# Turning and routing the second token tile by halves inside the output projection, with the residual products in three places

### What is the reference?

```python
for layer in range(DEPTH):
    hn = rms_norm(h, norm_mix[layer])
    mix = even_mixer(hn, ...) if layer % 2 == 0 else conv_mixer(hn, ...)   # each ends in "@ w_out"
    h = h + mix
    h = h + hier_moe(rms_norm(h, norm_ffn[layer]), w_router_group[layer], ..., w_down[layer])

def hier_moe(h, w_rg, b_rg, w_re, b_re, w_g, w_u, w_d):
    g_prob = softmax(x2 @ w_rg + b_rg)                 # top 1 of 4 groups
    e_logits = (x2 @ w_re + b_re)[chosen group]        # top 2 of 8 experts in it
    ...
    hb = silu(xb @ w_g[e]) * (xb @ w_u[e])             # for the tokens of expert e
    y = segment_sum((hb @ w_d[e]) * row_w, row_tok)    # added back to its tokens
```

### What does the change do?

TensorE turns the first half of the second tile's columns after four of the last eight projection products, and multiplies them with the router (k = 0 to 3) before the last one; a new semaphore `row_half` tells it that these columns have been added. The other half is turned and multiplied after the projection. The sixteen-instruction group of residual products is divided: four products (first tile) before the rank products, two after them and ahead of the gather, two after the gather and ahead of expert 0. `h_free` follows the last of them. VectorE copies the turned half 0 after `choose` of the first tile.

```diff
-            def norm_turn(i, t):
+            def norm_turn(i, t, halves=(0, 1)):
                 if i == 0:
                     pe.wait_ge(hn_ready, t + 1)
+                elif halves == (0,):
+                    pe.wait_ge(row_half, i // 2 + 1)
                 else:
                     pe.wait_ge(h_ready, NT * (i - 1) + t + 1)
...
-                for kh in range(2):
+                for kh in halves:
...
-            def logits(l, t):
-                for k in range(KD):
+            def logits(l, t, ks=range(KD)):
+                for k in ks:
...
             def out_rows1(i, l, o, w_of, done):
                 for n in range(2):
                     for c in range(KD):
-                        if n == 0 and c == 4:
-                            norm_turn(i, 0)
+                        if c == 4:
+                            norm_turn(i, n, ((0, 1), (0,))[n])
+                        if n == 1 and c == KD - 1:
+                            logits(l, 1, range(4))
                         last = pe.matmul(bank[o + n][:, :], mixT[:, c, P:2 * P], w_of(c)[:, c % 4, n * 512:(n + 1) * 512],
...
-                norm_turn(i, 1)
-                logits(l, 1)
-
-            def residual_in(l, n):
-
-                for t in range(NT):
-                    for c in ((0, 1, 3), (2,))[n]:
...
-                if n == 1:
+                norm_turn(i, 1, (1,))
+                logits(l, 1, range(4, KD))
+
+            def residual_in(l, t, cs):
+
+                for c in cs:
...
+                if (t, cs[-1]) == (1, Q - 1):
                     last.then_inc(h_free, 1)
...
-                residual_in(l, 0)
+                residual_in(l, 0, (0, 1, 3))
                 pe.wait_ge(RS["gshift"], NT * l + 2)
-                residual_in(l, 1)
+                residual_in(l, 0, (2,))
                 pe.wait_ge(RS["chosen_ready"], NT * l + 2)
...
                 last.then_inc(RS["rank_done"], 1)
+                residual_in(l, 1, (0, 1))
...
                 gather(S, 0, 0)
                 gather(S, 0, 1)
+                residual_in(l, 1, (2, 3))
                 for n in range(NE):
...
                 dve.wait_ge(done, 2)
-                residual_half(i, 1, 0, banks[1])
+                residual_half(i, 1, 0, banks[1]).then_inc(row_half, 1)
                 choose(l, 0)
+                turned_half(i, 1, 0)
                 dve.wait_ge(done, 3)
                 residual_half(i, 1, 1, banks[1]).then_inc(h_ready, 1)
-                rows_turned(i, 1)
+                turned_half(i, 1, 1)
+                mean_of(i, 1)
+                root_of(i, 1)
                 choose(l, 1)
```

More of the change, by code:

```diff
@@ L212, in build @@
         ld_last = [sem(f"ld_last{f}") for f in range(4)]
+        row_half = sem("row_half")
         h_free, ld_half = sem("h_free"), sem("ld_half")
@@ L468, in logits @@
                                      w_router[:, l, k, :], start=(k == 0), stop=(k == KD - 1))
-                last.then_inc(RS["logits"], 1)
+                if KD - 1 in ks:
+                    last.then_inc(RS["logits"], 1)
             def out_rows1(i, l, o, w_of, done):
@@ L481, in out_rows1 @@
                         logits(l, 0)
-                norm_turn(i, 1)
-                logits(l, 1)
-            def residual_in(l, n):
-                for t in range(NT):
-                    for c in ((0, 1, 3), (2,))[n]:
[L489 to L495, removed]
-                if n == 1:
+                norm_turn(i, 1, (1,))
+                logits(l, 1, range(4, KD))
+            def residual_in(l, t, cs):
+                for c in cs:
+                    o = bank[4 + c][:, t * 256:(t + 1) * 256]
+                    if l == 0:
+                        last = pe.matmul(o, ident, h[:, t, c * 256:(c + 1) * 256], start=(t == 0), stop=False)
+                    else:
+                        last = pe.matmul(o.rearrange("p (q k) -> p q k", k=KD), ident,
+                                         h_k[:, t, :, 32 * c:32 * c + 32].rearrange("p k q -> p q k"),
+                                         start=(t == 0), stop=False)
+                if (t, cs[-1]) == (1, Q - 1):
                     last.then_inc(h_free, 1)
```

### What does the profiler show before the change?

One profiled execution on the slowest core, in us unless ns is written; L12 is line 12 of the kernel. 1 busy time (PEld: TensorE's weight loads), 2 busy tenths in 40 slices (PEclk: granted clock), 3 DMA queues, 4 the chain that ended last, 5 costly groups with the idle time before them and its releaser, 6 DMA issues.

```text
span 1165.9 us, 20658 instructions
## 1 busy us (share of the span) xinstructions
PE 882.5 (76%) x9324; PEld 539.2 (46%) x9324; DVE 202.5 (17%) x506; ACT 145.9 (13%) x344; POOL 65.2 (6%) x44
## 2 busy tenths in 40 slices
PE   8999998666666666667689999976666676767666
PEld 5666565333333333333378856643333333333333
DVE  7956321000000000000032224100000000000000
ACT  3444211000000000000010001100000000000001
POOL 5970000000000000000000000000000000000000
PEclk9999999888788988897899998988898888797888
DMA  9337899999999999999999514999999999999997
GB/s 350 130 146 303 355 375 423 423 422 424 423 423 421 422 423 424 422 422 423 420 425 419 220 72 185 421 421 425 422 422 424 422 422 422 422 424 422 422 422 289
DMA packets 57422, 440.07 MB, mean 377 GB/s; under 512 B 6512, under 2 KB 8560, under 8 KB 15472
## 3 DMA queue, kind: packets, MB, share of 16 engines
q1 hardware_dynamic: 57328, 438.67, 90.8%
HBM read 437.60 MB, written 1.05 MB: 376 GB/s over the span
## 4 chain that ended last, share of the span: by engine, by line
SPq 60%; PE 24%; DMA 9%; DVE 2%; issue 2%; POOLq 1%; ACT 1%; POOL 1%; DVEq 0%; ACTq 0%
SPq L317 48%; SPq L324 10%; PE psum L866 7%; DMA ring<-in_w_expert_up 6%; PE psum L538 3%; PE psum L477 2%; DMA stage<-in_w_expert_down 2%; PE psum L570 2%; PE psum L522 1%; PE psum L844 1%; PE psum L883 1%; PE psum L558 1%; DMA d_bglu<-in_d_bglu 1%; PE psum L661 1%; PE psum L709 1%
## 5 line engine op out<-in xcount | busy, mean ns | idle before, releaser
L538 PE MATMUL psum<-ring,keep 128*32 128x256 f32 x4096 | 324.2, 473 | 249.4 <-issue 131.4
L538 PEld LDWEIGHTS psum<-ring,keep 128*32 128x32 f32 x4096 | 157.0, 131 | 403.5 <-issue 212.2
L1041 DVE TENSOR_TENSOR stage<-stage,psum 128x128 f32<-128x128 f32 x64 | 18.4, 288 | 753.2 <-ACT stage L1398 753.2
L570 PE MATMUL psum<-ring,keep 128*32 128x256 f32 x1504 | 92.2, 386 | 1.3 <-ACT keep L1403 1.3
L1398 ACT ACTIVATE stage<-psum 128x128 f32<-128x128 f32 x64 | 17.7, 277 | 561.4 <-PE psum L538 561.4
L866 PE MATMUL psum<-keep,ring 128*128 128x256 f32 x384 | 83.3, 380 | 1.7 <-DVE keep L914 1.7
L866 PEld LDWEIGHTS psum<-keep,ring 128*128 128x128 f32 x384 | 73.0, 190 | 11.6 <-DVE keep L914 1.9
L558 PE MATMUL psum<-stage,keep 32*128 32x256 f32 x1024 | 76.4, 414 | 1.0 <-ACT stage L1409 1.0
L522 PEld LDWEIGHTS psum<-keep 128*128 128x128 f32 x512 | 61.3, 197 | 16.3 <-issue 16.3
L522 PE MATMUL psum<-keep 128*128 128x128 f32 x512 | 66.8, 286 | 1.3 <-DVE keep L1023 1.3
L570 PEld LDWEIGHTS psum<-ring,keep 128*32 128x32 f32 x1504 | 45.0, 111 | 41.4 <-issue 18.0
(11 more groups left out here) (217 smaller groups left out, 585.4 us busy)
## 6 DMA issues: line engine op xcount, KB each, us to landing
ring<-in_w_expert_gate SPq DMA_DIRECT2D x128, 1024.0 KB, 30.5
ring<-in_w_expert_up SPq DMA_DIRECT2D x128, 1024.0 KB, 31.5
ring<-in_w_expert_down SPq DMA_DIRECT2D x46, 2048.0 KB, 31.7
stage<-in_w_expert_down SPq DMA_DIRECT2D x14, 2048.0 KB, 31.9
ring<-in_w_in_conv SPq DMA_DIRECT2D x6, 2048.0 KB, 27.8
ring<-in_w_in_even SPq DMA_DIRECT2D x2, 2048.0 KB, 13.5
ring<-in_w_out_even SPq DMA_DIRECT2D x2, 2048.0 KB, 10.5
stage<-in_w_expert_down SPq DMA_DIRECT2D x8, 512.0 KB, 24.3
```

Source lines behind the costliest of these rows:

```text
L538: last = pe.matmul(bank[0][c * CAP:(c + 1) * CAP, 0:256], x[:, k, :], both[:, k, :, c * P:(c + 1) * P], start=(k == 0), stop=(k == KD - 1))
L570: last = pe.matmul(bank[3][c * CAP:(c + 1) * CAP, 0:256], turned[b][:, f * CAP:(f + 1) * CAP], (first if first is not None and f < 2 else ...
```

### How fast was the old version?

| | |
|---|---|
| time, median of 3 | 1170.29 us (1166.3 to 1171.56) |
| profiled execution | 1167.64 us, span 1165.9 us |
| busy share | PE 76%, weight loads 46%, DVE 17%, ACT 13%, POOL 6% |
| chain of waits, by share | queue of transfers (SPq) 60%, PE 24%, DMA 9% |
| DMA queue 1 | 438.67 MB, 90.8% of 16 engines' time; 377 GB/s mean |

### Faster or slower?

Change in run time: +0.53%.

The changed kernel takes 1175.88 us (median of 9 runs, 1174.9 to 1178.74) and the kernel before 1169.9 us (9 runs on the same chip): a ratio of 1.0053, 95% interval 1.0037 to 1.0070, or 6.2 us longer. The prediction was 1171.8 us with a range up to 1175.5 us, and it gave a loss of over 0.5% a chance of 0.06: the side was right, the size was not. The profiled execution took 1174.9 us, with a span of 1173.1 us (1165.9 us before).

The account below looks back on a forecast made before the run. Experts' weights at full transfer rate take nearly all the time, so each layer's stream restart at expert 3's first loads counts: 2.1 us lost in layer 0 less 0.3 gained in layer 1, 1.8 longer, 1171.8 us, range 1167.5 to 1175.5.

Parts of the forecast that it names:

- The halves cost about nothing: Projection and router: projection's end 1.4 us later, 1.0 us leaves the path behind; router ends 0.4 to 0.5 us later (layer 0).
- Two pairs of products leave VectorE's cover in layer 0, 1.7 us: Layer 0 residual products: 0.3 us over a wait, 0.9 us behind the gather; with the router's 0.45, expert 0 1.7 us later.
- The displaced load, priced at 0.4 us in layer 0: Load into `h`, issued behind the gather: 1 MB (2.5 us) ahead of expert 3's; layer 0's stream restarts about 2.1 us later.
- Layer 1 gains 0.3 us: Layer 1: gather 2.5 us earlier, two products (1.8 us) follow, expert 0 0.7 us earlier; pays for the load, 0.3 gained.
- The strongest way to the other side: Displaced load costs nothing, layer 1 keeps its 2.5 us, layer 0 at +1 us: 1169 us; no chance of its own given.

### Why the side was right and the size was wrong

**Main cause.** The residual products' new places make the kernel slower, through two things: the 1 MB load into the memory of `h`, which waits for the last residual product, comes too late, and expert 0 of layer 0 begins 3.0 us later. With the residual products moved alone the kernel took 1174.73 us, 1.0038 of the kernel before; with turning and routing by halves alone 1170.14 us, 0.9999. That the load is a large part is shown by two more runs. With the same work but all residual products ahead of the gather, so that the load was issued at 151.67 us instead of 156.12, the ratio fell from 1.0053 (1.0037 to 1.0070) to 1.0010 (0.9997 to 1.0024), although expert 0 began no earlier. With the load left out it was 1.0009, while the kernel before gained nothing by leaving it out (0.9998). Before, the load was issued at 146.60 us, behind the last loads that were due and ahead of a gap in the transfers; now the gap passes empty, and the load stands at the head of a stream that then runs at 420 to 424 GB/s to the end of the layer and sets its length.

**The steps that failed.** The forecast was 1.8 us longer, 2.1 lost in layer 0 and 0.3 gained in layer 1. Up to the issue of the last expert's down weights layer 0 lost 5.2 us: 3.0 until expert 0 begins, where 1.7 were forecast, and 2.2 from there, where 0.4 were. The larger miss is the price of the displaced load, the other TensorE's clock. The sum doesn't quite add up either: 1170.29 + 1.8 is 1172.1 us, not 1171.8.

**The halves cost about nothing: right.** Half a turn and half of the router's products were forecast to delay the projection's end by 1.4 us and the router's end by 0.4 to 0.5 us in layer 0. The last eight projection products with what lies between them went from 6.96 to 8.29 us (+1.33), and with the halves alone expert 0 of layer 0 began 0.44 us later. In layer 1 they were forecast to leave the router's end level; from the start of the last eight projection products it came after 11.64 us, 0.44 later than the 11.20 us of the old order in an execution whose router ran at the full clock.

**Two pairs of products leave VectorE's cover in layer 0, 1.7 us: the order right, the clock missed.** The forecast moved four residual products out of the time in which VectorE picks the experts, two of them partly into a later wait of TensorE and two behind the gather, all at the full clock. With four more products, of no use to the result, put into the 2 us in which TensorE now waits for the second tile's choice, the clock stayed at 1.00 and expert 0 began 1.34 us later than before. In the changed kernel it was 2.99 us. The forecast took 0.46 us a product and 3.81 us for the gather from a stretch at a granted clock of 1.00. Measured were 0.87 us a product for the pair ahead of the gather and 4.43 us for the gather, at 0.50 and 0.81: 0.8 + 0.6 = 1.4 us that the sum didn't have.

**The displaced load, priced at 0.4 us in layer 0 (restart 2.1 us later, expert 0 only 1.7): the mechanism right, the size far off.** The forecast let the start-up of the queue swallow nearly all of its 2.5 us. From expert 0's start to the issue of the last expert's down weights it takes 404.50 us in the changed kernel, 404.59 with the residual products moved alone and 404.53 with the idle stretch filled, all with the load issued at expert 0's start; it takes 402.27 us before, 402.16 with the halves alone and 402.39 with all residual products ahead of the gather, all with the load issued at least 4 us ahead of expert 0. So the load costs 2.1 to 2.4 us in layer 0, close to the whole of its 2.5. By bytes 1.2 us of it show already in the first 12 us, where the other weights are 497 KB behind. Behind that point the changed kernel's trace loses another 1.5 us against the two others with the late load, in a slow stretch where a down projection took 3.09 us for 1.91 and the granted clock was 0.50 from 574 to 584 us; nothing shows that the change causes it.

**Layer 1 gains 0.3 us, since an earlier gather more than pays for the displaced load: not borne out.** Expert 0 began 1.12 us earlier (0.7 was forecast), but the trace of the kernel before had a clock of 0.67 there, and an execution in the old order with its router products at 1.00 was as quick (25.38 us from the first router products to expert 0, 25.31 after the change). So the whole change gained nothing there; with the residual products moved alone it was 24.88 us, 0.5 less than the old order at the full clock, and the halves take that back. To the end of the kernel it then took 442.25, 441.71 and 441.97 us in the three traces that issue the load at expert 0's start, and 440.88 to 442.60 in the other five, from which layer 1's share of the load's cost can't be told. Up to the issue of the last expert's down weights it was 399.74, 399.15 and 399.40 us with the late load and 398.31 to 399.03 us in the three other traces that have the load: some 0.8 us. From layer 1's first router products to that issue the changed kernel took 425.05 us for 424.74: 0.3 us lost, where 0.3 were to be gained.

**The strongest way to the other side** was that the displaced load fills the queue's start-up and costs nothing. The two runs that issued it earlier or left it out refute that.

**What stays open.** The medians give the load a good 5 us (1.0053 to 1.0010), the traces some 3 in both layers; by the intervals the first is anything from 1.5 to 8.5 us. The other way round, with the load issued early the medians leave 1.2 us (at most 2.8) for expert 0's later start, where that run's trace shows 3.0 us in layer 0. And whether the change makes the low clock of layer 0 more frequent isn't settled: it was there in three of three traces with the idle stretch (the changed kernel, the one without the load, the one with all products ahead of the gather), and with the residual products moved alone, which had no such stretch; it was absent with the stretch filled and with the halves alone; and of two traces in the old order (the kernel before, and the same without the load) one had it and one had not. So the 1.4 us may in part be paid by the kernel before as well. The run with the stretch filled agrees with a low clock brought on by the wait, and one trace is no proof.

### What carries over to other kernels?

When work is moved behind a wait, look at what else waits for its last instruction. Here a product of 0.46 us held a semaphore that released a transfer of 2.5 us, and an off-path transfer in an idle gap of the queue became part of the stream that sets the time. Where the engine that does the work is busy throughout, splitting a chain between two points of it moved work here and saved none: look for its idle time, count it before and after, and price both sides for a low clock as well.

### What was not expected of the hardware?

- The granted clock fell to 0.50 some microseconds after the projection's end in most traces, with TensorE mostly busy in between, and for very different lengths: 149 to 152.5 us in the changed kernel, some 10 us long in layer 0 with the residual products moved alone, none in layer 0 of the kernel before and 7 us in its layer 1. The Trainium skill, "TensorE: Matmul & The Clock Gate", Part 1, has the two levels 1.2 and 2.4 GHz; the traces agree, with 0.50 and 1.00 granted and 0.87 and 0.43 us for one and the same product of layer 0.
- In layer 1, where the rows are read with a stride of 128 elements, a residual product takes 0.89 us at a clock of 0.51 (3.54 us for four) and 0.90 us at 1.00 (1.80 us for two): the full clock gives it nothing, and it takes twice as long as the contiguous one of layer 0 (0.43 us).
- Ahead of the change, the start of the projection differs by 2.3 us between traces (122.22 to 124.50 us), so differences below that are read from stretches and not from absolute times.
